# Gate projections of the GLA heads placed between GLA readouts, head norms and state updates, in place of the value projections

## Chip, cores and metric

The kernel runs as one program on the eight cores of one Trainium2 chip (two dies of four cores). Time is device microseconds of the slowest core, from launch to end; lower is better.

## What is computed

One layer of a streaming encoder on a prompt of 1024 frames and on 16 new frames of each of eight running streams, all in float32. Cut to what the change touches:

```python
gq, gk, gv, gr, glr, mq, mk, mv, mo, mi, mf = split(rmsnorm(x) @ w_in)
o_g, S_new = gla(gq, gk, gv, log_a, S0)          # S_t = diag(a_t) S_{t-1} + k_t^T v_t; o_t = q_t S_t
o_g = head_rmsnorm(o_g, gla_norm) * silu(gr)     # gate of the GLA heads
h_m, C, n, m = mlstm(mq, mk, mv, i_pre, log_f, C0, n0, m0)
h_m = head_rmsnorm(sigmoid(mo) * h_m, m_norm)    # gate of the mLSTM heads
x = x + concat(o_g, h_m) @ w_out
x = x + conv_ffn(rmsnorm(x))                     # 2816 wide
```

There are 4 GLA heads (key 64, value 128) and 4 mLSTM heads (128). The states after the last frame are outputs too.

## The kernel before, in words

Each core owns a window of T = 146 columns: 16 frames of its own stream, 2 of halo and 128 prompt frames. Up to about 200 us it also works over all 896 earlier prompt frames, to have the recurrent states in front of its window. From there on everything is on the window alone.

Every projection is a unit of 128 output features: eight float32 matmuls of 128x128 weights on 146 columns, which the trace shows as 16 matmul records on L513. Its weights (512 KB) come through a ring of 8 slots, loaded by SyncE in the order of `STREAM`; the load of a unit waits until the unit eight places ahead is done (`wait_free`, L367). For a `gv` unit it waits also for the last `prefix_s`, because `prefix_s` multiplies the same weights with a summed prefix to give the GLA state in front of the window. The unit's place in `PROJ` decides its place in `STREAM` and which of four PSUM banks it uses.

The order of work on all engines is one list written by hand in `schedule()`. Each engine walks the list and does its own part of each step, strictly in that order, with semaphores between engines:

- `mm x`, `evac x`: TensorE multiplies unit x (L513), VectorE scales it out of PSUM (L1174). `gv` are the GLA values, `gr` the GLA gates, `mo` the mLSTM gates.
- `mixed_m h`: readout of mLSTM head h (L709 to L712), then five VectorE steps. `mixed_g p`: readout of a pair of GLA heads (L723 to L728); it needs the turned values (`turn`, `turn_late` of gv) and `prefix_s`.
- `head_sum kind p`: ScalarE squares a pair of heads, TensorE sums them (L733), VectorE adds epsilon and takes a reciprocal (L1353, L1354). `head_root`: ScalarE square root (L804). `head_scale`: VectorE writes two heads into the mixed output (L1367), for GLA after a product with the gate (L1366).
- `state_m h`, `state_g p`: state updates, small matmuls (L751 to L753, L741 to L743), some with only 16 or 18 rows.
- `sigmoid gr`: ScalarE sigmoid of all gates, VectorE product with the gates themselves (L1277). `warm`: a dummy square root on one element, which makes ScalarE load the table with the root.
- `mm_first out0` to `out3` (L524): the mLSTM half of the first four output units; `mm out0` to `out3` (L513): their GLA half.
- Small matmuls share PSUM banks in a ring (`Ring`); a step waits until the step that had its bank last has been read.

`mm_first` waits for the four mLSTM heads of the mixed output, and `mm out0` for one GLA head after the other:

```python
if x == "out0":
    pe.wait_ge(sem("mixed"), n + 1)
```

Of the kernel before, what the change touches and what calls it, by code (L numbers as in the profile page):

```python
# [39 lines left out]
H = 4  # L40
# [22 lines left out]
def span(w):  # L63
# [12 lines left out]
SPLIT = [u for g in GROUPS for u in g]  # L76
WBUF = GK + GATES
PROJ = ("gk0", "gk1", "gate", "gq0", "gq1", "mv0", "mv1", "mv2", "mv3", "mk0", "mk1", "mk2", "mk3",
        "mq0", "mq1", "mq2", "mq3", "mo0", "mo1", "mo2", "mo3", "gr0", "gr1", "gr2", "gr3", "gv0", "gv1", "gv2", "gv3")
JOBS = list(PROJ) + [f"out{d}" for d in range(KD)] + [f"{x}{f}" for f in range(NF) for x in ("ffg", "ffu")] \  # L80
    + [f"down{d}" for d in range(KD)]
JOB = {x: i for i, x in enumerate(JOBS)}
# [12 lines left out]
def schedule():  # L95

    pre = lambda g, i: [("pre", g, i)]
    own = lambda x: [("mm", x), ("evac", x)]
    split = lambda x: [("split", x)]

    o = [("warm",), ("window",), ("mm", "gk0")] + split("gk0") + [("mm", "gk1")] + split("gk1") + [("mm", "gate")] + split("gate")
    o += [("xp", 0), ("mm", "gq0"), ("xp", 1), ("xp", 2), ("norm1",)] + pre(0, 0) + [("evac", "gk0"), ("xp", 3)] + pre(0, 1)
    o += [("evac", "gk1"), ("xp", 4)] + pre(0, 2) + [("evac", "gate"), ("xp", 5)] + pre(0, 3) + [("xp", 6)] + pre(0, 4)
    o += split("mv0") + pre(0, 5) + split("mv1") + pre(0, 6)
    o += [("evac", "gq0")] + own("gq1") + own("mv0") + own("mv1") + [("xn", i) for i in range(NP)]

    o += [("prefix_rstd",)] + pre(1, 0) + split("mv2") + pre(1, 1) + [("gates_turned", 0), ("gates_turned", 1)]
    o += split("mv3") + pre(1, 2)
    for i in range(NP):
        o += [("decay_z", i)] + (pre(1, 3 + i // 2) if i % 2 else [])  # L110
    o += [("decay_logs",)] + pre(1, 6) + own("mv2") + own("mv3") + split("mk0") + split("mk1") + pre(2, 0) + pre(2, 1) + pre(2, 2)
    for i in reversed(range(NP)):
        o += [("suffix", i)] + (pre(2, 3 + (5 - i) // 2) if i in (5, 3) else [])
    o += [("total",)] + pre(2, 5) + [("largest",)] + pre(2, 6) + [("largest_spread",)]

    o += own("mk0") + own("mk1") + split("mk2") + split("mk3") + pre(3, 0) + [("window_zeros",)]
    o += pre(3, 1) + [("decay_w", 0), ("decay_w", 1)] + pre(3, 2) + [("window_gates",)] + pre(3, 3) + [("window_rows",)]
    o += pre(3, 4) + [("decay_window",)] + pre(3, 5) + pre(3, 6)
    o += own("mk2") + own("mk3") + [("row_weights",), ("levels", 0)] + pre(4, 0) + pre(4, 1) + [("levels", 1)]
    o += [x for i in range(2, NP) for x in pre(4, i)]  # L120

    o += [("prefix_end",), ("zeros",), ("kg_split",), ("xu", 0), ("xu", 1), ("level_keys",)] + own("mq0") + own("mq1")
    o += own("mq2") + own("mq3") + [("level_queries", 0)] + [("prefix_c", h) for h in range(H)] + [("prefix_over",)]

    u = lambda i: [("u", i)] + ([("xu", i + 2)] if i + 2 < NP else [])
    o += u(0) + [("turn", "mv"), ("turn_late", "mv"), ("row_columns",), ("level_queries", 1)] + u(1) + [("turn", "mk"), ("turn_late", "mk"), ("turn_gk",)]
    o += u(2) + [("rows_spread", h) for h in range(2)] + u(3) + [("rows_spread", h) for h in range(2, H)] + u(4) + [("weights",)]
    o += [("key_query", h) for h in range(2)] + u(5) + [("key_query", h) for h in range(2, H)] + u(6)
    scores = [("score", l, p) for l in range(NL + 1) for p in range(2)]
    o += [("u_turned",)] + scores[0:4]  # L130
    for i in range(4):
        o += own(f"mo{i}") + scores[4 + 4 * i:8 + 4 * i]

    o += [("sigmoid", "mo")]
    for i in range(4):
        o += own(f"gr{i}") + [("mixed_m", i)]
    o += [("sigmoid", "gr"), ("warm",)] + [x for i in range(4) for x in own(f"gv{i}")] + [("head_sum", "m", 0), ("head_sum", "m", 1)]
    o += [("prefix_s", h) for h in range(2)] + [("turn", "gv"), ("turn_late", "gv")] + [("prefix_s", h) for h in range(2, H)] + [("head_root", "m", 0), ("head_root", "m", 1)]
    o += [("head_scale", "m", 0), ("head_scale", "m", 1), ("state_m", 0), ("state_m", 1)] + [("mixed_g", p) for p in range(2)]
    o += [("state_m", 2), ("head_sum", "g", 0), ("head_sum", "g", 1), ("head_root", "g", 0), ("head_root", "g", 1), ("state_m", 3)]  # L140
    o += [("head_scale", "g", 0), ("head_scale", "g", 1)]
    o += [("ffn",)] + [("mm_first", f"out{d}") for d in range(4)] + [("state_g", p) for p in range(2)]
    for d in range(4):
        o += [("mm", f"out{d}"), ("evac", f"out{d}")]
    o += [("state_out", p) for p in range(2)] + [("states_out",)]
    for d in range(4, KD):
        o += own(f"out{d}")
    for f in range(NF):
        o += [("mm", f"ffg{f}"), ("mm", f"ffu{f}")] + ([("norm2",)] if f == 0 else [])
        o += [("evac", f"ffg{f}"), ("conv", f), ("evac", f"ffu{f}")] + ([("gated", f - 1)] if f else [])  # L150
    o += [("gated", NF - 1), ("warm",), ("conv_out",)]
    for d in range(KD):
        o += own(f"down{d}")
    return o + [("norm3",)]
# [76 lines left out]

def build(nc, a, o):
    order = schedule()
    over = order.index(("prefix_end",))
    misc = Ring([(x, MISC_OWNER[x[0]], MISC_BANKS + (PRE_BANKS if n > over else ())) for n, x in enumerate(order) if x[0] in MISC_OWNER])
# [1302 lines left out]
```

How the kernel before makes its waits and increments, by code:

```python
    def __call__(self, ins, name=None):  # L199
        name = name or self.step
        self.n[name] = self.n.get(name, 0) + 1
        ins.then_inc(self.sem(name), 1)
        self.eng.wait_ge(self.sem(name), self.n[name])
# [120 lines left out]
        def wait_loaded(eng, x):  # L324
            eng.wait_ge(sem(f"slot_in{slot_of(x)}"), 16 * (PLACE[x] // SLOTS + 1))
# [1 line left out]
        def wait_filled(eng, name):  # L327
            eng.wait_ge(sem("misc_filled"), misc.filled(name))
# [1 line left out]
        def wait_phase(eng, *names):  # L330
            for n, v in names:
                eng.wait_ge(sem(n), v)
# [9 lines left out]
            def wait_free(x):  # L342
                kind, i = x
                if kind == "xp":
                    sp.wait_ge(sem("x_lo"), i + 1)
                elif kind == "xn":
                    sp.wait_ge(sem("xn_squared"), i + 1)
                elif kind == "xu":
                    sp.wait_ge(sem("u_summed"), i + 1)
                elif i < len(PROJ):
                    if JOBS[i] in SPLIT:
                        sp.wait_ge(*split_wait(JOBS[i]))
                    if JOBS[i].startswith("gv"):
                        sp.wait_ge(sem("misc_filled"), misc.filled(("prefix_s", H - 1)))
                    sp.wait_ge(sem("own_done"), i + 1)
                elif i < JOB["down0"]:
                    sp.wait_ge(sem("own_done"), i + 1)
                else:
                    last = (8 * (i - JOB["down0"]) + 7) // NF
                    sp.wait_ge(sem("own_done"), JOB["down0"] + last + 1)
```

## Time and profile before

| what | value |
|---|---|
| runs | 429.48, 431.66, 478.4 us; median 431.66 |
| span of the profiled execution (slowest core, 5) | 429.2 us; no time of its own beside the span is given |
| span of cores 0 to 7 | 428.3, 426.3, 420.9, 429.0, 420.7, 429.2, 429.0, 427.7 us |
| mean granted TensorE clock of cores 0 to 7 | 0.972, 0.975, 0.990, 0.972, 0.991, 0.971, 0.977, 0.973 |
| busy on core 5 | TensorE 95%, VectorE 48%, ScalarE 29%, GpSimd 16% |
| HBM | 67.16 MB read, 160 GB/s over the span |

The run of 478.4 us was in a disturbed state and is not compared. Shares are averages over stages; a granted clock of 1.00 is 2.4 GHz and 0.50 is 1.2 GHz. "Busy" TensorE says that matmuls are under way, not that they run at the full clock.

### The profile page before, as it was taken

The numbers are of one execution on the slowest core, as the hardware profiler recorded it, in microseconds if no ns is written. First come the engines' busy times: TensorE is split into PE (matmuls) and PEld (weight loads), VectorE is DVE, ScalarE is ACT, GpSimd is POOL, SyncE is SP. The second block draws the span as 40 slices with busy tenths as digits, with TensorE's granted clock in tenths as the row PEclk, the third lists the DMA queues.
The fourth block names the chain that finished last, engine by engine and source line by source line (L and its number), as shares of the span: only waits on it lengthen the run. The fifth ranks groups of instructions, "written<-read, shape, count | busy, mean of one in ns | idle before, by whom it ended". The sixth has DMA issues, their size and how long they took to land.

```text
span 429.2 us, 7767 instructions; the slowest of 8 cores (420.7 to 429.2 us)
## 1 busy us (share of the span) xinstructions
PE 407.8 (95%) x3090; PEld 392.8 (91%) x3090; DVE 204.7 (48%) x447; ACT 124.2 (29%) x244; POOL 67.7 (16%) x61
## 2 busy tenths in 40 slices
PE   1989989999999999989999999999999999999992
PEld 1989989999999999979889997899999999999992
DVE  1775254353356037995655553565455455420003
ACT  2445851842346451634011122022000000021110
POOL 1994000002000039560000000050000000000000
PEclk9989999999999999998999995899999999999997
DMA  7988393300302027342334014099978888866811
GB/s 201 333 258 218 101 289 117 98 2 0 99 2 90 10 49 256 103 144 97 130 119 129 20 37 161 5 263 341 303 273 260 256 274 261 268 203 214 328 71 56
DMA packets 20217, 69.09 MB, mean 161 GB/s; under 512 B 2706, under 2 KB 3510, under 8 KB 20182
## 3 DMA queue, kind: packets, MB, share of 16 engines
q1 hardware_dynamic: 18918, 66.77, 48.7%
q0 software_dynamic: 688, 1.22, 0.9%
q10 hardware_dynamic: 576, 0.61, 0.7%
q8 instruction: 25, 0.41, 0.4%
q14 instruction: 10, 0.08, 0.1%
HBM read 67.16 MB, written 1.43 MB: 160 GB/s over the span
## 4 chain that ended last, share of the span: by engine, by line
PE 83%; DVE 8%; DMA 3%; POOL 3%; ACT 1%; issue 1%; ACTq 0%; DVEq 0%; POOLq 0%; SPq 0%
PE banks L513 35%; PE banks L498 10%; PE banks L539 7%; PE banks L540 7%; PE banks L541 7%; DMA xw<-in_xw 2%; DVE m_qx L1260 2%; PE banks L627 2%; POOL ring L400 2%; PE banks L524 1%; DVE m_qx L1261 1%; PE banks L693 1%; DMA ring<-in_xn 1%; POOL a_ks L394 1%; PE banks L711 1%
## 5 line engine op out<-in xcount | busy, mean ns | idle before, releaser
L513 PE MATMUL banks<-hw,ring 128*128 128x146 f32 x1168 | 152.1, 291 | 9.0 <-DMA ring<-in_w 9.0
L513 PEld LDWEIGHTS banks<-hw,ring 128*128 128x128 f32 x1168 | 149.5, 193 | 9.2 <-DMA ring<-in_w 9.0
L539 PE MATMUL banks<-p_w_hi,p_hT_hi 128*128 128x256 f32 (+1 forms) x280 | 82.0, 293 | 1.9 <-ACT p_gt L841 1.9
L540 PE MATMUL banks<-p_w_lo,p_hT_hi 128*128 128x256 f32 (+1 forms) x280 | 80.0, 286 | 0.0
L541 PE MATMUL banks<-p_w_hi,p_hT_lo 128*128 128x256 f32 (+1 forms) x280 | 79.6, 284 | 0.0
L539 PEld LDWEIGHTS banks<-p_w_hi,p_hT_hi 128*128 128x128 f32 x280 | 53.4, 191 | 2.4 <-ACT p_gt L841 2.1
L540 PEld LDWEIGHTS banks<-p_w_lo,p_hT_hi 128*128 128x128 f32 x280 | 53.4, 191 | 0.2
L541 PEld LDWEIGHTS banks<-p_w_hi,p_hT_lo 128*128 128x128 f32 x280 | 53.4, 191 | 0.0
L498 PE MATMUL banks<-f_hid,ring 128*128 128x146 f32 x352 | 44.0, 287 | 0.0
L498 PEld LDWEIGHTS banks<-f_hid,ring 128*128 128x128 f32 x352 | 43.9, 189 | 0.0
L1020 ACT ACTIVATE f_ge<-f_c 128x146 f32<-128x146 f32 x22 | 7.1, 325 | 71.8 <-DVE f_c L1409 71.8
L1185 DVE TENSOR_TENSOR xw<-banks,xw 128x146 f32<-128x146 f32 x8 | 2.5, 309 | 40.3 <-PE banks L498 40.3
L427 POOL TENSOR_TENSOR ring_lo<-ring,i_x 128x1024 fp32r<-128x1024 f32 x7 | 18.4, 2624 | 8.9 <-ACT i_x L903 8.8
L1180 DVE TENSOR_TENSOR f_g<-banks,f_rstd 128x146 f32<-128x146 f32 x22 | 6.8, 309 | 26.0 <-PE banks L513 26.0
L1055 DVE TENSOR_TENSOR p_w_lo<-ring,p_w_hi 128x1024 fp32r<-128x1024 f32 (+2 forms) x12 | 15.3, 1271 | 7.1 <-ACT p_w_hi L819 6.9
L616 PE MATMUL banks<-i_kg,i_x 128*128 128x256 f32 x56 | 17.6, 315 | 0.0
L849 ACT ACTIVATE a_ks<-banks,wsr 128x128 f32<-128x128 f32 x28 | 10.3, 368 | 25.0 <-PE banks L541 24.5
L1409 DVE SCALAR_TENSOR_TENSOR f_c<-f_g,taps,f_c 128x146 f32<-128x146 f32 x44 | 16.3, 371 | 1.6
L617 PE MATMUL banks<-l_kg,i_x 128*128 128x256 f32 x56 | 16.4, 293 | 0.0
L618 PE MATMUL banks<-i_kg,ring_lo 128*128 128x256 f32 x56 | 16.3, 291 | 0.0
L1060 DVE TENSOR_TENSOR p_hT_lo<-ring,p_hT_hi 128x1024 fp32r<-128x1024 f32 x7 | 13.4, 1911 | 6.0 <-ACT p_hT_hi L823 5.9
L400 POOL TENSOR_TENSOR ring<-ring,cols 128x1024 f32<-128x1024 f32 x7 | 16.0, 2320 | 0.1
(322 smaller groups left out, 510.2 us busy)
## 6 DMA issues: line engine op xcount, KB each, us to landing
ring<-in_w SPq DMA_DIRECT2D x103, 512.0 KB, 4.8
ring<-in_xn SPq DMA_DIRECT2D x14, 512.0 KB, 4.9
ring<-in_xp SPq DMA_DIRECT2D x7, 512.0 KB, 9.7
m_masks<-in_masks SPq DMA_DIRECT2D x1, 657.0 KB
xw<-in_xw SPq DMA_DIRECT2D x1, 292.0 KB, 3.5
xw<-in_xw ACTq DMA_DIRECT2D x1, 292.0 KB, 8.0
out_y<-f_y SPq DMA_DIRECT2D x2, 146.0 KB, 2.0
out_y<-f_y ACTq DMA_DIRECT2D x2, 146.0 KB, 2.3
```

Source lines behind the costliest of these rows:

```text
L400: pool.tensor_tensor(x, x, cols[:, K_N1:K_N1 + KD].unsqueeze(2).to_broadcast([P, KD, P]), ALU.mult).then_inc(sem("x_gained"), 1)
L427: G(pool.tensor_tensor(ring_lo[:, n, :], ring[:, n, :], hi["x"][:, i % 2, :].bitcast(F32), ALU.subtract), "xu_lo")
L498: u = pe.matmul(out, ring[:, slot_of(("w", JOB["down0"] + n // 8)), n % 8 * P:(n % 8 + 1) * P], ff["hid"][:, f, :], start=f == 0, stop=f = ...
L513: u = pe.matmul(out, ring[:, slot_of(("w", j)), k * P:(k + 1) * P], mov[:, k, :], start=n == 0, stop=n == KD - 1)
L539: pe.matmul(out, x_hi, w_hi, start=k == 0, stop=False)
L540: pe.matmul(out, x_hi, w_lo, start=False, stop=False)
L541: u = pe.matmul(out, x_lo, w_hi, start=False, stop=k == KD - 1)
L616: pe.matmul(to, x_hi, kg_hi, start=i == 0 and k % 2 == 0, stop=False, skip_group_check=True)
L617: pe.matmul(to, x_hi, kg_lo, start=False, stop=False, skip_group_check=True)
L618: u = pe.matmul(to, x_lo[:, at], kg_hi, start=False, stop=i == NP - 1, skip_group_check=True)
L1055: V(dve.tensor_tensor(lo, src, hi.bitcast(F32), ALU.subtract), "w_lo" if n == len(parts) - 1 else None)
L1409: V(dve.scalar_tensor_tensor(out=c, in0=g[:, f, j:j + T], scalar=taps[:, f, j:j + 1], in1=c, op0=ALU.mult, op1=ALU.add), "convolved" if j ...
```

## The change

The list of units swaps the four `gr` and the four `gv`. In the schedule the `gv` units now alternate with the mLSTM readouts, as the `gr` units did. `prefix_s` and the turning of the values follow at once. The four `gr` units stand one by one between the GLA readouts, the head sums and two of the state updates. Two mLSTM state updates (`state_m` 2 and 3) move behind `mm_first` and in front of `state_g`. `sigmoid gr` stands behind `gr3`, and a second `warm` behind it, since the first now loads the root's table before the mLSTM heads' norm.

```diff
-        "mq0", ..., "mo3", "gr0", "gr1", "gr2", "gr3", "gv0", "gv1", "gv2", "gv3")
+        "mq0", ..., "mo3", "gv0", "gv1", "gv2", "gv3", "gr0", "gr1", "gr2", "gr3")
...
     o += [("sigmoid", "mo")]
     for i in range(4):
-        o += own(f"gr{i}") + [("mixed_m", i)]
-    o += [("sigmoid", "gr"), ("warm",)] + [x for i in range(4) for x in own(f"gv{i}")] + [("head_sum", "m", 0), ("head_sum", "m", 1)]
-    o += [("prefix_s", h) for h in range(2)] + [("turn", "gv"), ("turn_late", "gv")] + [("prefix_s", h) for h in range(2, H)] + [("head_root", "m", 0), ("head_root", "m", 1)]
-    o += [("head_scale", "m", 0), ("head_scale", "m", 1), ("state_m", 0), ("state_m", 1)] + [("mixed_g", p) for p in range(2)]
-    o += [("state_m", 2), ("head_sum", "g", 0), ("head_sum", "g", 1), ("head_root", "g", 0), ("head_root", "g", 1), ("state_m", 3)]
-    o += [("head_scale", "g", 0), ("head_scale", "g", 1)]
-    o += [("ffn",)] + [("mm_first", f"out{d}") for d in range(4)] + [("state_g", p) for p in range(2)]
+        o += own(f"gv{i}") + [("mixed_m", i)]
+    o += [("warm",), ("prefix_s", 0), ("prefix_s", 1), ("turn", "gv"), ("turn_late", "gv"), ("prefix_s", 2), ("prefix_s", 3)]
+    o += own("gr0") + [("head_sum", "m", 0), ("head_sum", "m", 1), ("mixed_g", 0)]
+    o += own("gr1") + [("head_root", "m", 0), ("head_root", "m", 1), ("head_scale", "m", 0), ("head_scale", "m", 1)]
+    o += [("mixed_g", 1), ("state_m", 0)] + own("gr2") + [("head_sum", "g", 0), ("head_sum", "g", 1), ("state_m", 1)]
+    o += own("gr3") + [("sigmoid", "gr"), ("warm",), ("ffn",)] + [("mm_first", f"out{d}") for d in range(4)]
+    o += [("head_root", "g", 0), ("head_root", "g", 1), ("head_scale", "g", 0), ("head_scale", "g", 1)]
+    o += [("state_m", 2), ("state_m", 3)] + [("state_g", p) for p in range(2)]
     for d in range(4):
         o += [("mm", f"out{d}"), ("evac", f"out{d}")]
```

## Rows read from the trace of the kernel before

**Rows 1.** The page: granted clock in 40 slices of 10.7 us, and the chain by engine
```profile
PEclk9989999999999999998999995899999999999997
...
PE 83%; DVE 8%; DMA 3%; POOL 3%; ACT 1%; issue 1%; ACTq 0%; DVEq 0%; POOLq 0%; SPq 0%
```

**Rows 2.** Cores: span from first to last instruction and mean granted clock
```profile
core 2: 420.9 us, clock 0.990
...
core 5: 429.2 us, clock 0.971
core 6: 429.0 us, clock 0.977
```

**Rows 3.** Windows of core 5: stretch, length, busy time (count) by engine, clock, DMA
```profile
255.00:260.00 5.00, 5.00 (x23) 3.85 (x21) 2.24 (x7) 0.41 (x1) 0.00 (x0) 0.73 0.84 257
260.00:265.00 5.00, 5.00 (x16) 3.86 (x16) 0.94 (x3) 1.31 (x3) 0.00 (x0) 0.50 0.40 164
...
270.00:275.00 5.00, 5.00 (x30) 4.25 (x29) 3.39 (x11) 0.28 (x1) 0.00 (x0) 0.91 0.00 0
```

**Rows 4.** TensorE of core 5 in order: start, length, line, operands, count
```profile
253.19 0.39 PE L751 MATMUL banks<-b_mv,b_mk 128*128 128x129 f32 x2
...
267.21 6.05 PE L524 MATMUL banks<-o_mix,ring 128*128 128x146 f32 x32
273.10 0.59 PE L741 MATMUL banks<-b_gv,b_gk 128*128 128x256 f32 x2
...
276.37 12.24 PE L513 MATMUL banks<-o_mix,ring 128*128 128x146 f32 x96
```

**Rows 5.** TensorE of core 2, same work, in order of time
```profile
250.81 0.39 PE L751 MATMUL banks<-b_mv,b_mk 128*128 128x129 f32 x2
...
252.82 0.52 PE L723 MATMUL banks<-m_sc,b_gv 128*128 128x146 f32 x2
...
255.04 0.49 PE L723 MATMUL banks<-m_sc,b_gv 128*128 128x146 f32 x2
...
258.54 1.22 PE L733 MATMUL banks<-o_sq,ones_h 128*128 128x292 f32 x4 [0.19 <-ACT o_sq L1000]
...
260.55 4.25 PE L524 MATMUL banks<-o_mix,ring 128*128 128x146 f32 x32
264.64 0.59 PE L741 MATMUL banks<-b_gv,b_gk 128*128 128x256 f32 x2
...
267.91 12.24 PE L513 MATMUL banks<-o_mix,ring 128*128 128x146 f32 x96
```

**Rows 6.** TensorE of core 6, first and last piece of the same work
```profile
254.10 0.39 PE L751 MATMUL banks<-b_mv,b_mk 128*128 128x129 f32 x2
...
274.45 12.24 PE L513 MATMUL banks<-o_mix,ring 128*128 128x146 f32 x96
```

**Rows 7.** TensorE of core 5 while gate projections and mLSTM readouts alternate
```profile
220.51 0.41 PE L709 MATMUL banks<-h_sw,ones 128*128 128x146 f32 x2
...
222.86 2.24 PE L513 MATMUL banks<-hw,ring 128*128 128x146 f32 x16
```

**Rows 8.** ScalarE of core 5 around the second sigmoid and its table
```profile
235.55 1.28 ACT L892 ACT_TABLE_LOAD   x1
236.84 0.20 ACT L892 ACTIVATE small<-ones 1x1 f32<-1x1 f32 x1
```

**Rows 9.** VectorE of core 5: one head root's inputs, one scaled head
```profile
244.96 0.46 DVE L1353 TENSOR_SCALAR s_rh<-banks 128x292 f32<-128x292 f32 x1 [0.18 <-PE banks L733]
245.45 1.98 DVE L1354 RECIPROCAL s_rh<-s_rh 128x292 f32<-128x292 f32 x1
...
271.07 0.37 DVE L1367 SCALAR_TENSOR_TENSOR o_mix<-o_og,cols,s_rh 128x146 f32<-128x146 f32 x1
```

**Rows 10.** SyncE's queue, 200 to 300 us: what its issues waited for, us, times
```profile
SPq L367 <- PE banks L627: 15.0, 1, 15.0
```

**Rows 11.** DMA issues, 215 to 300 us: queue, count, size, median us to landing
```profile
ring<-in_w SPq DMA_DIRECT2D x22, 512.0 KB, 7.0
```

More of the change, by code:

```diff
@@ L78 @@
 PROJ = ("gk0", "gk1", "gate", "gq0", "gq1", "mv0", "mv1", "mv2", "mv3", "mk0", "mk1", "mk2", "mk3",
-        "mq0", "mq1", "mq2", "mq3", "mo0", "mo1", "mo2", "mo3", "gr0", "gr1", "gr2", "gr3", "gv0", "gv1", "gv2", "gv3")
+        "mq0", "mq1", "mq2", "mq3", "mo0", "mo1", "mo2", "mo3", "gv0", "gv1", "gv2", "gv3", "gr0", "gr1", "gr2", "gr3")
 JOBS = list(PROJ) + [f"out{d}" for d in range(KD)] + [f"{x}{f}" for f in range(NF) for x in ("ffg", "ffu")] \
```

## The prediction

> **What bounds the kernel now.** I read the page's slices and its chain first [rows 1]. TensorE carries 83% of the chain and no other engine more than 8%, so a change outside TensorE counts only where it makes TensorE wait. The line of the granted clock has 9 in nearly every slice, and one 5 with an 8 beside it, at 257 to 279 us, in the stretch that the change touches.
>
> The cores come next [rows 2]. Core 5, the slowest, has 429.2 us at a mean clock of 0.971, core 2 has 420.9 at 0.990. So the same program differs by 8 us between cores, and the clock goes with it. Then the windows of core 5 [rows 3]: from 255 to 275 us TensorE is busy in all of 5.00 us of each window, yet its clock is 0.73, 0.50 and 0.91. TensorE is not idle there; it is slow. The level is the lower one, 1.2 GHz.
>
> What this costs is read by following one piece of work, from the first `state_m` (L751) to the first GLA half of an output unit (L513 on o_mix), on three cores. Core 2, which never falls there, needs 267.91 - 250.81 = 17.10 us [rows 5]. Core 5 needs 276.37 - 253.19 = 23.18 [rows 4], so it loses 6.08. Core 6 needs 274.45 - 254.10 = 20.35 [rows 6] and loses 3.25. A window's mean clock c means 2 x (1 - c) of it at the low level: on core 5 that is 2.7 us of the first window, all of 260 to 270, and 0.9 of the last, 13.6 in all [rows 3], the window left out there at 0.50 too. A microsecond at the low clock thus costs 6.08 / 13.6 = 0.45.
>
> What TensorE did before it fell, at 260 - 2.7 = 257.3: from 253.19 on, 4.1 us of `state_m` and `mixed_g`, matmuls of few rows or few columns, each behind a weight load [rows 3, 4]. The clock came back at 270 + 0.9 = 270.9, 3.7 us after the dense matmuls of L524 began at 267.21 [rows 3, 4]. That cores 2 and 4 (mean clock 0.990 and 0.991) never fell here in the same order shows that whether a core falls is partly luck of timing, not a property of the order alone.
>
> **The change part by part.** TensorE's instructions are the same in kind and number, only their order differs, so at the full clock the work costs the same. Three things can differ: the clock, waits, and transfers.
>
> *The clock in the middle.* Before, `state_m` twice (2.01 us), `mixed_g` twice (2.22 each, 252.82 to 255.04), a third `state_m`, the head sums and a fourth follow one another: 9.7 us from 250.81 to 260.55 with no projection between [rows 5]. Now a `gr` unit stands after `prefix_s` and head sums, after the first `mixed_g`, after `mixed_g` with one `state_m` (2.22 + 1.0 = 3.2 us), and after head sums with one `state_m`. The nearest row is the stretch in which projections and mLSTM readouts already alternate: 222.86 - 220.51 = 2.35 us of small matmuls, then a unit [rows 7]; there the page's clock stays at 9 [rows 1]. The longest new gap between units is 3.2 us, so a fall there is possible but not likely. I put the gain at the whole loss of this stretch, 6.1 on core 5 and 3.25 on core 6; the other end is nothing.
>
> *The clock in the tail.* Two `state_m` now join the two `state_g` in front of `out0`: 2.01 + (267.91 - 264.64 = 3.27) = 5.3 us of small matmuls in one piece [rows 5]. That is longer than the 4.1 us before the fall of core 5. Lower end: the `state_g` pair alone ran at the full clock on core 2, so 0. If it falls as the tail ends, the way back takes 3.7 us of dense work as on core 5, and costs 3.7 x 0.45 = 1.7. If it falls inside, the rest of the tail is slow too; the nearest row for that is core 6, whose one short fall cost 3.25 [rows 6], the upper end. I take 1.7 to 3.2 for most cores, since a piece of this kind made six of the eight fall before.
>
> *Waits of TensorE.* Count from the start of the GLA head sums on TensorE. `gr3` ends 1.05 + 0.96 + about 2.05 = 4.0 us later (258.54 to 260.55 for the first two; a unit is 16 records, half of the 32 that L524 does in 4.09 [rows 5]). VectorE starts on the head sums about 0.8 us after TensorE, takes 2 x (0.46 + 1.98) and gaps = 5.0 [rows 9], one `state_m` (0.75), and scales `gr3` at 6.9, behind all that. `mm_first out3` needs that bank at 4.0 + 3 x 1.02 = 7.1: hidden, by 0.2. Then ScalarE: table 1.28 [rows 8], sigmoid 0.69, table 1.28 and dummy 0.20 [rows 8], two roots of 0.45. That is 3.9, or 4.2 with gaps, so 11.1. VectorE then multiplies and scales four heads, 0.31 + 0.37 each [rows 9], the first pair after the first root: the last head is ready near 13.9. TensorE reaches `out0` at 4.0 + 4.09 + 5.3 = 13.4 and needs the last head 0.75 later, at 14.1. So the two added table loads, 2.6 us, lie beside `mm_first` and the tail. Their cover is 0.2 us wide; with a low clock in the tail it is wider. Cost 0, upper end 1. The first chain, of the mLSTM norm, has more than 8 us of cover between its sums and `mm_first`. The 0.19 us wait of core 2 before the GLA head sums [rows 5] goes, since `gr2` now stands there.
>
> The Trainium skill (ScalarE: Activation LUTs, What ACT_TABLE_LOAD costs) adds a drain to each load and counts about 2.66 us a switch. Here the next activation starts 0.01 us after the load [rows 8], so the trace has 1.28. By the page the two switches would cost 2.8 us more, and `out0` would wait 2.6.
>
> *Transfers.* SyncE waited 15.0 us, once, for `prefix_s` (L627) to free the first value slot [rows 10]. That wait now stands in front of the loads of `out0` to `out3` rather than `out4` to `out7`. `prefix_s` ends about 16 us before `mm_first`, and a load lands in 7.0 us at the median [rows 11], so it is hidden by 9 us. `out4` to `out7` are asked for as each `gr` unit ends, `out7` last; about 9.4 us remain to `out0` and 10 more to its own turn. Behind them in the queue stand the FFN loads, which wait for `out0` as before. Cost 0. GpSimd's order does not change. VectorE has `state_m` 2 and 3 (1.5 us) just ahead of the first output units' evacuation, a delay of about 1 us; those banks are needed only 4 us later. Cost 0.
>
> **The sum.** On core 5: 429.2 - 6.1 + (1.7 to 3.2) = 424.8 to 426.3. On core 6: 429.0 - 3.25 + (1.7 to 3.2) = 427.5 to 429.0. Core 6 had reached the stretch later than the others, so it now sets the end: 428.2. Each run differs in which core is late and which falls, so I take 427.7. The two undisturbed runs have a mean of 430.6, 1.4 above the profiled span. Together: 429.1, rounded to 429.0 us, 0.6% under the median.
>
> **The rivals.**
> *The clock holds throughout.* For it: the alternating stretch [rows 7], and `state_g` at full clock [rows 5]. Against: the 5.3 us tail. Core 6 then gives 425.8 and, if no core comes late, core 5 gives 423.1: with 1.4, 424.5 to 427.2. Chance 0.22.
> *The order does nothing for the clock.* Falls move, but cost what they did: 430.6. The Trainium skill (TensorE: Matmul & The Clock Gate, HAM oscillation) lets the clock fall after TensorE was idle between bursts; by that rule neither order loses anything and the change is worth 0. The trace disagrees: clock 0.50 with 5.00 of 5.00 us busy [rows 3]. Chance 0.15.
> *Slower: `out0` waits for the gates.* Mechanism: sigmoid and both tables stand behind `gr3` and VectorE's two reciprocals, and everything from `out0` on waits. It decides once that chain is over 0.2 us longer than counted. With 2 to 3 us of waiting, an idle TensorE also falls to the low clock in the tail at full price: core 6 at 429.0 + 3, with 1.4 about 433.4; a second fall in the 3.2 us gap adds 1.7: 435. For it: cover of 0.2. Against: every length in the chain is measured. Chance 0.13.
>
> **How the numbers follow.** Forecast 0.50, at 429.0. The range of 80% takes in the first two rivals but for an extreme and stops inside the last: 425.0 to 432.5. About 2% of 431.66 is what a measurement of this kernel can tell, so faster means under 423.0 and slower over 440.3. Even the clock held throughout ends above 423.0 unless the late cores vanish: faster 0.05. Slower needs 9 us, more than the last rival gives: 0.03. Same 0.92.
>
> **What would show it.** The granted clock on most cores should be 1.00 from the mLSTM readouts to `mm_first`, with a shorter fall in `state_m`, `state_g` or the first output units. TensorE should show no idle time before `out0` beyond 0.5 us. The first `state_m` should no longer stand at the head of ten microseconds of small matmuls. I am wrong if the fall stays between the `gr` units, if L513 on o_mix waits for VectorE's L1367, or if SyncE's wait on L627 reaches `mm_first`.

## The result, and the profile after

| | before | after |
|---|---|---|
| median of 5 runs each | 431.66 us | 455.12 us |
| lowest and highest run | 429.48, 478.4 | 453.55, 455.61 |
| ratio after to before, 95% interval | | 1.0554 [1.0518, 1.0591] |

The change is 5.5% slower. I had forecast 429.0 and a range up to 432.5. The ratio leaves out executions in which only some cores had a low granted clock (456.7 and 478.4 of before, 453.55 of the changed kernel), but for the changed kernel the low clock is the effect itself, and its other four runs (453.66 to 455.61) have it on all eight cores.

The page of the changed kernel, the slices of the granted clock on its slowest core, core 2, then the spans and mean clocks of all cores in the same execution (453.55 us):

```profile
PEclk9999999999999999999999978888888888888887
```

```profile
core 0: 445.9 us, clock 0.921
core 1: 445.5 us, clock 0.922
core 2: 451.7 us, clock 0.915
core 3: 451.2 us, clock 0.918
core 4: 426.8 us, clock 0.983
core 5: 419.4 us, clock 0.990
core 6: 449.6 us, clock 0.921
core 7: 450.4 us, clock 0.920
```

Against [rows 1, 2], the 5 of slice 25 is gone, as forecast. A 7 stands in slice 24, a short fall to 0.50 of core 2 from 265.6 to 272.4 us, and from there to the end the line has 8. Cores 4 and 5 have no such stretch: 426.8 us, and 419.4 on core 5, where it was 429.2 [rows 2]. The other six took 445 to 452. Cores 2, 3, 6 and 7 have the low stretch from 277 to 279 us on; cores 0 and 1 had theirs earlier, from 162 to 321 us.

Windows of core 3, one of the four (stretch, length, busy time and count by engine, clock, DMA):

```profile
270.00:275.00 5.00, 5.00 (x40) 4.89 (x40) 4.32 (x14) 0.98 (x3) 0.72 (x2) 1.00 0.44 116
275.00:280.00 5.00, 5.00 (x37) 5.00 (x37) 4.29 (x14) 0.84 (x3) 1.35 (x4) 0.87 1.02 301
280.00:285.00 5.00, 5.00 (x36) 5.00 (x35) 1.27 (x5) 0.80 (x3) 3.45 (x7) 0.81 0.96 319
360.00:400.00 40.00, 40.00 (x269) 40.00 (x269) 13.80 (x42) 4.52 (x11) 0.58 (x1) 0.81 0.64 199
435.00:440.00 5.00, 5.00 (x36) 5.00 (x35) 0.31 (x1) 0.75 (x2) 0.44 (x1) 0.81 0.00 0
440.00:445.00 5.00, 2.60 (x19) 2.19 (x18) 1.63 (x3) 0.74 (x2) 0.00 (x0) 1.00 0.00 0
```

The clock is 0.81, a level between the two that I had reckoned with. The window from 275 has 0.87, so it began (1 - 0.87) / 0.19 x 5 = 3.4 us before 280, at 276.6, and it ended at 440: 163.4 us in all. At 0.81 a dense matmul stream loses 0.19 of its time: 163.4 x 0.19 = 31 us. Core 3 is 451.2 - 419.4 = 31.8 us longer than core 5. On this core one stretch at one clock level is the whole slowdown.

TensorE of core 3, where the new order shows:

```profile
249.26 2.24 PE L514 MATMUL banks<-hw,ring 128*128 128x146 f32 x16
...
254.49 2.26 PE L514 MATMUL banks<-hw,ring 128*128 128x146 f32 x16
...
258.52 2.26 PE L514 MATMUL banks<-hw,ring 128*128 128x146 f32 x16
260.62 4.27 PE L525 MATMUL banks<-o_mix,ring 128*128 128x146 f32 x32
264.73 0.38 PE L752 MATMUL banks<-b_mv,b_mk 128*128 128x129 f32 x2
...
266.74 0.70 PE L742 MATMUL banks<-b_gv,b_gk 128*128 128x256 f32 x2
...
270.11 13.36 PE L514 MATMUL banks<-o_mix,ring 128*128 128x146 f32 x96
```

(Lines are one higher than in the kernel before.) The units `gr1` to `gr3` stand apart, `mm_first` takes 4.27 us at the full clock where it took 6.05 on core 5 before [rows 4], and `out0` starts at 270.11 without a wait, 6.3 us earlier than there. In front of it lie the 5.38 us of `state_m` 2, 3 and the two `state_g`, which I call light work: matmuls with few rows or few columns. What follows from `out0` on is dense. Six and a half microseconds after `out0` began, the clock was 0.81.

The gates, ScalarE of core 3:

```profile
263.65 1.28 ACT L947 ACT_TABLE_LOAD   x1 [8.56 <-DVE m_grT L1175]
264.95 0.69 ACT L947 ACTIVATE h_sig_r<-m_grT 128x584 f32<-128x584 f32 x1
265.65 1.28 ACT L893 ACT_TABLE_LOAD   x1
```

### The profile page after: what moved, and what is told of

It reads as the page before. It is cut to its first block, busy times and chain, and to the rows that moved or that the text cites. A ratio compares the mean times of both kernels' runs of the same rounds, so it can differ in the third digit from the quotient of the medians.

```text
span 451.7 us, 7770 instructions; the slowest of 8 cores (419.4 to 451.7 us)
## 1 busy us (share of the span) xinstructions
PE 430.6 (95%) x3090; PEld 415.4 (92%) x3090; DVE 204.6 (45%) x447; ACT 127.0 (28%) x247; POOL 67.8 (15%) x61
## 4 chain that ended last, share of the span: by engine, by line
PE 83%; DVE 9%; DMA 2%; POOL 2%; ACT 1%; issue 1%; ACTq 0%; DVEq 0%; POOLq 0%; SPq 0%
PE banks L514 38%; PE banks L499 12%; PE banks L540 6%; PE banks L541 6%; PE banks L542 6%; DVE m_qx L1261 2%; PE banks L628 2%; DMA xw<-in_xw 2%; POOL ring L401 1%; DVE m_qx L1262 1%; DVE p_hT_lo L1061 1%; PE banks L694 1%; POOL a_ks L395 1%; PE banks L525 1%; DMA ring<-in_xn 1%
## 5 line engine op out<-in xcount | busy, mean ns | idle before, releaser
L514 PE MATMUL banks<-hw,ring 128*128 128x146 f32 x1168 | 170.0, 313 | 8.1 <-DMA ring<-in_w 8.1
L514 PEld LDWEIGHTS banks<-hw,ring 128*128 128x128 f32 x1168 | 166.8, 212 | 8.5 <-DMA ring<-in_w 8.1
L499 PE MATMUL banks<-f_hid,ring 128*128 128x146 f32 x352 | 52.5, 322 | 0.0
L499 PEld LDWEIGHTS banks<-f_hid,ring 128*128 128x128 f32 x352 | 52.4, 221 | 0.0
```

The costliest lines, as they stand in the source:

```text
L499: u = pe.matmul(out, ring[:, slot_of(("w", JOB["down0"] + n // 8)), n % 8 * P:(n % 8 + 1) * P], ff["hid"][:, f, :], start=f == 0, stop=f = ...
L514: u = pe.matmul(out, ring[:, slot_of(("w", j)), k * P:(k + 1) * P], mov[:, k, :], start=n == 0, stop=n == KD - 1)
```

## The experiments

All runs were timed beside the kernel before on the same chip, on four chips which I call A, B, C and D. The first set of four kernels ran on chip A, the second on B, the third on C, the fourth on D, the last two kernels on B again. The kernel before had 432.14, 431.75, 433.17, 432.34 and 431.78 us in them. It has one or two pairs of cores at a low clock itself now and then: in 3 of 25 runs on A, none of 14 on B, 3 of 7 on C, 1 of 13 on D. A was used in the first set only, so what was seen on A and not on B can be the chip or the time. The "tail" is the light work between `mm_first` and `out0`. In the expectations, A: the slow stretch at 0.50 kept the level of 0.81 away, and comes with its end; B: the swap itself (units, table loads); C: the long tail; D: the chip or the moment; E: one uninterrupted light stretch with dense work right behind it; F: the total of light time.

| kernel | chip | middle; light (idle) ahead of the dense stretch | us (runs) | 0.81 in |
|---|---|---|---|---|
| e1_gates_together | A | light; 3.3 | 431.25 (10) | no core |
| e2_short_tail | A | gates between; 3.3, waits 0.7 | 430.12 (9) | one pair in 1 run |
| e3_rest | A | gates between; 5.3 (6.4) | 435.78 (6) | 4 cores in 1 run |
| e4_before_filled | A | filled; 3.3 | 432.05 (10) | no core |
| a1_changed_again | B | gates between; 5.3 | 455.74 (4) | all cores |
| a2_one_state_in_tail | B | gates between; 4.3 | 466.48 (5) | 4 to 8 cores |
| a3_tail_split | B | gates between; 2.0, dense 1.1, 3.3 | 450.35 (4) | 0 to 2 pairs |
| a4_before_long_tail | B | light; 5.3 | 460.82 (4) | all, once 6 |
| b1_short_tail_pause | C | gates between; 3.3 (2.0) | 457.65 (6) | all cores |
| b2_before_ffn_pause4 | C | as before; (4.0) ahead of `ffg8` | 476.39 (6) | 4 to 8 cores |
| b3_before_ffn_pause12 | C | as before; (11.4) ahead of `ffg8` | 474.87 (6) | 6 to 8 cores |
| c1_states_spread | C | gates between; 1.6, 1.6, waits 1.1 | 453.14 (4) | 2 or 3 pairs |
| d1_all_spread | D | gates between; pieces of 1.0 to 1.6 | 425.38 (4) | no core |
| d2_short_tail_no_wait | D | gates between; 3.3, wait 0.2 | 454.03 (6) | 1 or 2 pairs |
| d3_short_tail_long_pause | D | gates between; 3.3 (6.4) | 461.54 (4) | all, once 6 |
| d4_before_ffn_pause1 | D | as before; (1.5) ahead of `ffg8` | 434.65 (11) | one pair in 4 runs |
| f1_rest_again | B | as e3 | 462.07 (4) | all cores |
| f2_short_tail_again | B | as e2 | 456.83 (5) | 3 or 4 pairs |

A pair is cores 0 and 1, 2 and 3, 4 and 5 or 6 and 7: in the records of the profiled executions both of a pair took the level together. The column counts all pairs whose mean clock shows the level, also those that took it long before the tail. The profiled executions have such pairs: cores 0 and 1 of the changed kernel from 162 us (they ended at 445.9 and 445.5), of a3 from 16 us (436.6 and 437.1), and of b1, b2 and b3 from some 160 us. Such a pair ends earlier than most that took the level behind the tail (446 to 461 in a1, a3 and a4), at the same mean clock of 0.91 to 0.93. By this the pairs that ended at 436 to 444 in e2, c1, d2 and d4 took it early too, but their traces were not kept.

**e1_gates_together.** The four `gr` units in their new place but three of them together, the light stretch in the middle and the tail as before:

```diff
-    o += own("gr0") + [("head_sum", "m", 0), ("head_sum", "m", 1), ("mixed_g", 0)]
...
+    o += own("gr1") + own("gr2") + [("head_root", "m", 0), ("head_root", "m", 1), ("head_scale", "m", 0), ("head_scale", "m", 1)]
+    o += own("gr3") + [("sigmoid", "gr"), ("warm",), ("state_m", 0), ("state_m", 1)] + [("mixed_g", p) for p in range(2)]
+    o += [("state_m", 2), ("head_sum", "g", 0), ("head_sum", "g", 1), ("head_root", "g", 0), ("head_root", "g", 1), ("state_m", 3)]
...
+    o += [("ffn",)] + [("mm_first", f"out{d}") for d in range(4)] + [("state_g", p) for p in range(2)]
```

> The changed kernel with its gr units standing together again, right after prefix_s, so that state_m, mixed_g, state_m, head sums and state_m follow one another without a projection, as before the change. Theory A (the granted clock of 0.81 comes because the cores no longer have their slow stretch at 0.50 in this place): the fall to 0.50 near 254 to 271 us is back on most cores, no 0.81, time about 430 us, ratio 1.00. Theory B (the swap of gv and gr in the weight stream and the second pair of table loads are to blame): 0.81 remains, 450 to 455 us. Theory C (the 5.3 us of small matmuls ahead of out0 and the step to dense ones behind them): no 0.81 either, since the tail is state_g alone, 430 us.

Measured: ratio 0.9982 [0.9962, 1.0003]. On chip A, swapping the projections costs nothing; see below for what that chip can tell.

**e2_short_tail and f2_short_tail_again.** `state_m` 2 and 3 out of the tail, between the halves of `prefix_s`:

```diff
-    o += [("warm",), ..., ("prefix_s", 2), ("prefix_s", 3)]
+    o += [("warm",), ..., ("state_m", 2), ("prefix_s", 2), ("state_m", 3), ("prefix_s", 3)]
...
-    o += [("state_m", 2), ("state_m", 3)] + [("state_g", p) for p in range(2)]
+    o += [("state_g", p) for p in range(2)]
```

> The changed kernel with state_m 2 and 3 moved out of the tail, to between the halves of prefix_s; only the two state_g, 3.3 us, stand before out0. Theory A: no core falls to 0.50 anywhere from 200 to 290 us, and 0.81 still comes for about 160 us: 450 to 455 us. Theory C: no 0.81, and no fall: 421 to 425 us. Theory B: 450 to 455 us.

> The same kernel as e2_short_tail: 3.3 us of light work ahead of out0 and 0.7 us of waits in it, 430.1 us. If that wait of 0.7 us is what kept 0.81 away where d2_short_tail_no_wait had it on some pairs, this one gives 429 to 431 us again. If the first set was quieter than the later ones, whatever the order, this one gives 450 to 456 us with 0.81 on one or more pairs of cores, as d2 and c1 did.

Measured: on chip A 0.9966 [0.9946, 0.9986], on chip B 1.0597 [1.0568, 1.0626]. The same kernel is at the time of before on one chip and 6% over it on another. On A, too, it missed the 421 to 425 us expected: in the profiled execution all eight cores fell to 0.50 for 2 to 7 us between 266 and 279 us, around the short tail and the waits behind it. The windows of core 3, the run on A and then the run on B:

```profile
300.00:400.00 100.00, 100.00 (x804) 100.00 (x803) 39.78 (x120) 10.64 (x29) 1.95 (x4) 1.00 0.78 257
```

```profile
300.00:400.00 100.00, 100.00 (x670) 100.00 (x669) 40.16 (x120) 8.69 (x24) 0.58 (x1) 0.81 0.65 212
```

The reader sees TensorE busy in all of both windows, with 804 records in one and 670 in the other. Even within one execution on B cores differ:

```profile
core 3: 453.6 us, clock 0.917
core 4: 424.6 us, clock 0.985
core 5: 427.4 us, clock 0.981
```

**e3_rest and f1_rest_again.** The changed kernel with TensorE waiting 6.36 us between the last `state_g` and `out0`, for 40 memsets of one column on GpSimd:

```diff
+    o += ... [("state_g", p) for p in range(2)] + [("rest",)]
...
+            def rest():
+                pool.wait_ge(sem("misc_filled"), misc.filled(("state_g", 1)))
+                for n in range(40):
+                    G(pool.memset(small[:, 28:29], 0.0), "rested")
...
+            def rest():
+                pe.wait_ge(sem("rested"), 40)
```

> The changed kernel with a rest of TensorE of some 5 to 10 us between state_g and out0, while GpSimd runs 40 small memsets one after another. The clock goes to 0.50 and comes back in the output units. Theory A: 0.81 is gone; the time is 424 to 428 plus the rest and about 1.7 us, so 432 to 440 us. Theories B: 0.81 remains, 460 us. Theory C: a step from rest to dense matmuls is there still, 0.81 remains, 460 us.

> The same kernel as e3_rest, which had light work of 5.3 us and then 6.4 us without matmuls ahead of out0, and 435.8 us. d3_short_tail_long_pause, with less light work and the same pause, had 461.5. If the two differ by what they do, this one gives 433 to 437 us again, with no core at 0.81. If the four kernels of the first set ran on a chip, or at a time, in which the level of 0.81 was hardly granted at all, and the pause behind light work brings it elsewhere, this one gives 458 to 465 us with 0.81 from about 281 us on most cores.

Measured: 1.0064 [1.0018, 1.0109] on A, 1.07 [1.0683, 1.0718] on B, with 0.81 on all cores from 282 to 287. The pause is no cure, and the sets differ by the chip or the time. The last column for chip A therefore says little of the other chips: e1 and e4 clear their orders on A alone.

**e4_before_filled.** The kernel before with three units of dense matmuls, result unused, among the `mixed_g`, so that its light middle is broken up:

```diff
-    ... ("state_m", 0), ("state_m", 1)] + [("mixed_g", p) for p in range(2)]
+    ... ("state_m", 0), ("state_m", 1), ("fill", 1), ("mixed_g", 0), ("fill", 2), ("mixed_g", 1), ("fill", 3)]
```

> The kernel before, with three extra dense groups of eight 128x146 matmuls (2.03 us each, their result unused) between state_m 1, the two mixed_g and state_m 2, so that the clock stays at 1.00 there. Theory A: 0.81 appears in the old order too; 431 - 6 + 6 + 25 = about 456 us. Theories B and C: no 0.81, 429 to 432 us.

Measured: 1.0018 [0.9992, 1.0044]. The 0.50 near 255 to 271 was gone, three fills of 2.0 us cost about what it had cost, and no core took 0.81. On chip A the end of the slow stretch did not bring the level. Whether it would elsewhere was not run.

**a1_changed_again.** The changed kernel itself.

> The changed kernel, nothing edited, in one session with the three below. None of the four kernels before showed 0.81 on both dies, so the theory that 0.81 comes with the absence of a slow stretch has fallen. Theory C (the 5.3 us tail of small matmuls in front of out0, which only this order has): 0.81 on nearly all cores again, 450 to 456 us. Theory D (0.81 is a matter of the chip or the moment, not of the order): 427 to 431 us, with 0.81 in no more than one run in ten, as in the kernel before.

Measured: 1.0547 [1.052, 1.0575], all cores at 0.81 from 277 to 280, for 160 to 164 us, also those that were at 0.50 until 273 to 276. The result repeats.

**a2_one_state_in_tail and a3_tail_split.** One `state_m` moved out of the tail, and the last `mm_first` moved into it:

```diff
-    o += [("state_m", 2), ("state_m", 3)] + [("state_g", p) for p in range(2)]
+    o += [("state_m", 3)] + [("state_g", p) for p in range(2)]
```

```diff
+    o += [("state_m", 2), ("state_m", 3), ("mm_first", "out3")] + [("state_g", p) for p in range(2)]
```

> The changed kernel with state_m 2 out of the tail, between the halves of prefix_s; state_m 3 and the two state_g remain, 4.3 us. Theory C: in between, 0.81 in some runs or none. Theory D: 427 to 431 us, no 0.81.

> The changed kernel with mm_first of out3 (1.02 us of dense matmuls) between state_m 3 and state_g 0: the same instructions, the tail in two pieces of 2.0 and 3.3 us. Theory C: no 0.81, and fewer falls to 0.50: 425 to 430 us. Theory D: the same time as a1.

Measured: a2 had 454.19 and 454.73 in the two runs in which all cores had the level once (1.0524 [1.0492, 1.0557]) and 466 to 482 in the others, in which two cores had mean clocks of 0.82 to 0.86, lower than one stretch gives; their traces were not kept. A microsecond less of tail does not take the level away. a3 had 428.60 in a run without the level and 450.2 to 452.2 with it on one or two pairs, of which one had it from 16 to 174 us, ahead of the tail. Cutting the tail in two makes it rarer than in a1, beside it on the same chip.

**a4_before_long_tail.** The kernel before, order and projections untouched, but for `state_m` 2 and 3, put into its tail:

```diff
-    o += [("state_m", 2), ("head_sum", "g", 0), ..., ("head_root", "g", 1), ("state_m", 3)]
+    o += [("head_sum", "g", 0), ..., ("head_root", "g", 1)]
...
+    o += [("ffn",)] + [("mm_first", f"out{d}") for d in range(4)] + [("state_m", 2), ("state_m", 3)] + [("state_g", p) for p in range(2)]
```

> The kernel before with only state_m 2 and 3 moved behind mm_first, in front of state_g, so that it has the same tail of 5.3 us as the changed one; the gates and values stay as before. Theory C: 0.81 on most cores in the old order too, about 455 us. Theory D, or that the tail needs the interleaved gates ahead of it: no 0.81, 427 to 432 us.

Measured: 1.0674 [1.0646, 1.0702]. The slices of the clock on its slowest core:

```profile
PEclk9989989999999999999999777888888888888888
```

and windows of its core 3, whose `out0` began at 272.33:

```profile
275.00:280.00 5.00, 5.00 (x37) 5.00 (x37) 2.83 (x10) 1.30 (x4) 1.16 (x3) 0.88 0.75 239
280.00:285.00 5.00, 5.00 (x42) 5.00 (x41) 3.77 (x13) 0.72 (x3) 2.03 (x5) 1.00 0.85 297
285.00:290.00 5.00, 5.00 (x37) 5.00 (x36) 0.78 (x3) 0.58 (x2) 2.44 (x5) 0.84 0.92 324
```

This is the cleanest edit of the runs: two steps of 1 us each moved behind `mm_first`, no projection touched, and 29 us more. The level needs neither the swap nor the gates between. Every core had also been at 0.50 in its light middle, so such a stretch does not keep 0.81 away, as theory A had it. In the profiled execution six cores took the level 8 to 13 us after `out0` began. Cores 0 and 1 had it from some 268.5 us, still inside the tail and 6 to 8 us after their `mm_first` began: for them the tail cannot be the cause. What stands ahead of that `mm_first` is the light middle, in which the head sums also waited 1.1 us for ScalarE, having lost the cover of one `state_m`. Which lull counted for this pair was not separated.

**b1_short_tail_pause and d3_short_tail_long_pause.** e2 with a pause of 2.0 and of 6.4 us ahead of `out0` (12 and 40 memsets), to ask whether idle time acts as light work does:

> e2_short_tail (only the two state_g before out0) with TensorE idle for about 2 us between state_g and out0, as long as the two state_m took that had been there; GpSimd's 12 small memsets hold it. Theory C1 (what counts is a light stretch of some 4 to 5 us on all cores and dense matmuls right behind it, whatever fills it): 0.81 for 160 us on most dies, 450 to 456 us. Theory C2 (it is the state_m matmuls themselves in that place): none, 430 to 433 us.

> b1_short_tail_pause with 40 instead of 12 memsets: TensorE idle for about 6.4 us rather than 2.0 between state_g and out0. It asks why e3_rest had no 0.81. If a long pause lets the clock go to 0.50 on every core and the dense work begins at half power: none, 433 to 436 us. If e3 was without it for another reason: 0.81 as in b1 and b3, 460 us.

TensorE of core 3 in b1, the last light matmul and `out0` behind the pause:

```profile
265.44 0.59 PE L749 MATMUL banks<-b_gv,b_gk_s 16*128 16x256 f32 x2
268.02 7.16 PE L519 MATMUL banks<-o_mix,ring 128*128 128x146 f32 x36 [1.99 <-POOL small L440]
```

Measured: 1.0602 [1.0573, 1.0631] and 1.0668 [1.0622, 1.0714], with 0.81 from 279 to 283 on most cores of b1 (on cores 0 and 1 already from 160) and from 281 to 285 on all of d3. Two more runs of b1 had 490 and 491 us, with two or four cores at mean clocks of 0.81 to 0.82. Idle time acts as light work does, and the `state_m` are not needed.

**b2, b3 and d4: a pause in the FFN.** The kernel before with TensorE waiting 4.02, 11.35 and 1.52 us ahead of `ffg8`, in the middle of dense work, far from all light work:

```diff
+        o += [("rest",)] if f == 8 else []
```

> The kernel before with TensorE idle for about 4 us once, in the middle of the dense FFN, ahead of ffg8. Theory C1: 0.81 comes some 7 us behind the pause and lasts to the end, 105 us at 0.81, so about 432 + 4 + 20 = 456 us. Theory C2, or that it takes something special at out0: 432 + 4 + up to 2 for the lower clock, 436 to 438 us.

> The same with a pause of about 11 us. After it the clock comes back from 0.50 over some microseconds. Theory C1 with a soft return (as e3_rest suggests): no 0.81, 432 + 11 + 2 = 445 us. If any pause does it: 0.81 behind it, 463 us. Theory C2: 445 us.

> The kernel before with a pause of TensorE of about 1.5 us in the middle of the FFN, ahead of ffg8 (b2 had 4.0 us and 0.81 in every run). Theory E: too short, 433 to 435 us with 0.81 no more often than in the kernel before. If any pause in dense work on all cores does it: 453 to 455 us.

The pause and the windows of core 4 in b2:

```profile
322.67 5.54 PE L519 MATMUL banks<-hw,ring 128*128 128x146 f32 x29 [4.02 <-POOL small L440]
```

```profile
325.00:330.00 5.00, 5.00 (x35) 5.00 (x35) 2.03 (x6) 0.33 (x1) 0.00 (x0) 0.83 0.36 116
330.00:335.00 5.00, 5.00 (x42) 5.00 (x41) 2.33 (x7) 0.32 (x1) 0.00 (x0) 0.99 0.81 230
335.00:340.00 5.00, 5.00 (x35) 5.00 (x35) 2.26 (x7) 0.33 (x1) 0.00 (x0) 0.81 0.75 245
```

and the same place on core 3 of d4:

```profile
322.74 5.50 PE L519 MATMUL banks<-hw,ring 128*128 128x146 f32 x42 [1.52 <-POOL small L440]
```

```profile
325.00:330.00 5.00, 5.00 (x43) 5.00 (x42) 2.86 (x9) 0.33 (x1) 0.00 (x0) 1.00 0.61 205
...
335.00:340.00 5.00, 5.00 (x42) 5.00 (x42) 2.65 (x8) 0.34 (x2) 0.00 (x0) 1.00 0.82 292
```

Measured: with the wait of 4.02 us the median is 476.39 (455.0 to 497.3). In the profiled execution cores 0 and 1 took the level twice, from 160 us, ahead of the pause, and again behind it; the other six took it behind the pause alone and ended at 450.5 to 455.5, against 429.2 for the slowest of before [rows 2]. The wait of 1.52 us has 1.0042 [1.0018, 1.0065] in the runs without 0.81, and one pair at 0.92 mean clock in the four others (440.6 to 443.5). These pairs ended at 436 to 442, where those of b2 that took the level behind the pause ended at 450 to 456, so that the short pause is probably not what gave it to them. b3 has 1.077 [1.0662, 1.0879] in the two runs in which all cores had the level once. So neither the tail nor its matmuls are special: a lull of some microseconds, with dense work right behind it, is enough on chip C. The clock goes to 0.81 some 8 to 12 us after the dense work resumes. One reservation: chip C gave the kernel before a low clock in 3 of 7 runs, on cores 0 to 3, without any pause. What ties the level to the pause is its onset right behind it on all eight cores.

**c1_states_spread, d1_all_spread, d2_short_tail_no_wait.** Three ways to keep the new order and break the tail up. c1 is e2 with the two `state_g` between the `mm_first`; d2 is e2 with `state_m` 1 moved behind `gr3`, which leaves the tail of 3.3 us but shortens the wait behind it; d1 spreads everything:

```diff
-    o += own("gr3") + [("sigmoid", "gr"), ("warm",), ("ffn",)] + [("mm_first", f"out{d}") for d in range(4)]
+    o += own("gr3") + [("sigmoid", "gr"), ("warm",), ("ffn",), ("mm_first", "out0")]
...
-    o += [("state_m", 2), ("state_m", 3)] + [("state_g", p) for p in range(2)]
+    o += [("state_m", 2), ("mm_first", "out1"), ("state_g", 0), ("mm_first", "out2"), ("state_m", 3), ("mm_first", "out3"), ("state_g", 1)]
```

> e2_short_tail with the two state_g put between the mm_first of out1, out2 and out3, so that no light stretch is over 2 to 3 us from the mLSTM readouts to the FFN. All theories C: no 0.81, and no fall to 0.50 behind 200 us: out0 starts at about 267.5 us, 422 to 427 us, ratio 0.98 to 0.99. If a core-wide high load without any slow stretch is what brings 0.81 (theory A, once more): 450 us.

> The changed kernel with the same instructions in front of out0, but taken in turn: mm_first out0, state_m 2, mm_first out1, state_g 0, mm_first out2, state_m 3, mm_first out3, state_g 1. No light piece is over 1.6 us and out0 waits for nothing. Theory E (0.81 follows when matmuls go dense at once after one stretch whose light or idle time is over some 4 us in one piece): none, 423 to 426 us. Theory F (the light time is summed over the ten microseconds or so in front of the dense work, or it is the order of the change as such): 0.81 as in c1_states_spread, 450 to 455 us.

> e2_short_tail with state_m 1 moved behind gr3, so that VectorE scales gr3 0.75 us earlier and out0 no longer waits 0.7 us for the last GLA head. The stretch before out0 is then as in e4_before_filled: four mm_first, two state_g (3.3 us), out0. Theory E: no 0.81, and fewer falls to 0.50 than in e2: 422 to 426 us, ratio about 0.985. Theory F: 0.81, 450 us, since the state_m before mm_first adds light time.

TensorE of core 7, the slowest of d1, and a window of it:

```profile
261.26 1.16 PE L525 MATMUL banks<-o_mix,ring 128*128 128x146 f32 x8
262.26 0.38 PE L752 MATMUL banks<-b_mv,b_mk 128*128 128x129 f32 x2
...
263.21 1.26 PE L525 MATMUL banks<-o_mix,ring 128*128 128x146 f32 x8
264.31 0.59 PE L742 MATMUL banks<-b_gv,b_gk 128*128 128x256 f32 x2
...
270.63 12.24 PE L514 MATMUL banks<-o_mix,ring 128*128 128x146 f32 x96
```

```profile
300.00:400.00 100.00, 100.00 (x804) 100.00 (x803) 38.87 (x117) 11.05 (x30) 2.39 (x5) 1.00 0.78 261
```

Measured: d1 has 425.38 us, 0.9825 [0.9795, 0.9855] of before. No core took 0.81 in any of its four runs, nor, in the profiled one, 0.50 between 200 and 414 us, while d3 beside it on the same chip had 0.81 nearly everywhere. It holds the same light work as the changed kernel (5.3 us), in four pieces, with no wait: the total of light time, theory F, is out, and so is theory A in its plain form, since d1 has no slow stretch either. Each of its four runs (425.06 to 425.72) is faster than every run of before beside it (431.10 and more), by 1.75% together. It was run on chip D alone, and the changed kernel itself never on D; d2 and d3 stand in for it there. c1 has its pieces short too but waits 0.42, 0.17, 0.24 and 0.23 us for the GLA heads inside `out0`, and two or three pairs had 0.81, in two of the runs one of them early by its end at 442 to 444. That waits join with the light work that they follow fits this, but c1 has both, and chip C gave the level readily, so it is not shown. d2 had it on one or two pairs in each run; in the profiled one the other six cores ended at 422.5 to 426.8.

**Taken together.** On each of the chips B, C and D the number of pairs grows with the lull ahead of dense work. On D: pieces of at most 1.6 us without a wait, none; 3.3 us, one or two; 3.3 us and a pause of 6.4, nearly all. On C: pieces with short waits, two or three; 3.3 us and a pause of 2.0, all. On B: 5.3 us cut in two, none to two; in one piece, all. One thing more counts. The kernel before has the same 3.3 us tail as f2 and on chip B none of its 14 runs was over 433, while f2 had 455 and more in all five. It differs from f2 in the swap, in the waits of f2 inside `out0` (some 0.7 to 0.9 us) and in what lies before: the long light middle with its stretch at 0.50. That stretch did not help a4, with its longer tail. e4, which would tell, ran on chip A only. So a lull with dense work behind it is shown as a cause, by a4 and b2 with it and d1 without; what else decides at 3.3 us is not settled. All lulls here came on all cores at nearly the same time; whether one on a single core would do it was not tried.

## Why the prediction was wrong

1. *The clock in the middle, a gain of 6.1 us on core 5.* Right. With the `gr` units apart no core of the profiled execution fell to 0.50 in the middle (cores 0 and 1 were at 0.81 there), and core 5, which kept 1.00 until 410 us, ended at 419.4 against 429.2 [rows 2]. That is 9.8 us less. Some 1.5 of the rest is a fall that core 5 had before at 190 to 200 us (3.4 us at 0.50, at the 0.45 of the prediction) and not now; the other 2 were not followed.
2. *The clock in the tail, 1.7 to 3.2 us.* This is the step that failed. That something would happen in those 5.3 us was right, and on cores 2, 4 and 6 the clock did fall to 0.50 around 265 to 276. But I priced the tail by the two levels of [rows 3] alone, with "the way back takes 3.7 us of dense work" as its end. The runs show a third level, 0.81, that follows when dense work resumes and stays for 160 us: 31 us, ten times my upper end. In the profiled execution it came behind the tail on four cores, and the two that had it from 162 us lost less; in the four other runs all eight cores have a mean clock of 0.91 to 0.93. With 6.1 off and 31 on, core 5's 429.2 becomes 454; the measured core 2 has 451.7.
3. *The sentence "at the full clock the work costs the same".* It held, but it made me count only clock losses inside the stretch that was moved. The loss lies in output units and FFN, whose instructions nobody touched. The slower rival, `out0` waiting for the gates, also ended at 435, and no rival had the clock fall behind the stretch. So the chance of 0.03 for slower came from the wrong list.
4. *Waits of TensorE, 0.* Right. On core 3 `gr3` was scaled at 263.26 and the last GLA head by 270.7; `out0` ran from 270.11 without a break and, by the 0.75 us of the prediction, needed that head near 270.86, so the cover of 0.2 us held as counted.
5. *The tables, 2 x 1.28, hidden.* Right. The load took 1.28 and the next activation began 0.02 us later (263.65, 264.95), no drain between.
6. *Transfers, 0.* Right: core 3 shows no wait of TensorE between 200 and 300 us. SyncE waited longer for `prefix_s`, which answers to [rows 10], but nothing came late for it:

```profile
SPq L368 <- PE banks L628: 23.7, 1, 23.7
```

The times of before had a clue. Of its five runs beside this result two were at 456.7 and 478.4, and I set the one that I saw aside as disturbed. On chips A, C and D, too, it has runs of 444 to 493 us with some cores at low clocks; in all it is 9 of 64 runs, against 9 of 9 of the changed kernel. Something existed that was worth 3 to 14%; I did not ask what an order does to how often it is granted.

The Trainium skill (TensorE: Matmul & The Clock Gate, Seeing it yourself) tells of a peak-current limiter that takes a whole die to 13/16 of the clock within some 5 to 20 us once three of its cores run dense matmuls, and holds it while the load lasts. The level agrees (0.81), and so does the delay (6.5 us on core 3, 8 to 12 us in b2). Three things don't, and the measurement decides: the kernel before and d1 ran dense matmuls on all eight cores at 1.00 from some 280 to 410 us ([rows 1], and the window of d1 above), the level came by pairs of cores instead of dies, and it ended after 160 us with the load still on (below). By that rule both kernels would have had 0.81 in their dense part, and the change would have cost nothing by it.

## What to carry to other kernels

Where all cores run dense matmuls, do not gather the small matmuls or waits of TensorE into one lull ahead of the dense stretch; put them between dense units in pieces, as d1 did, and look at the clock of the work *behind* the edit, which may lose ten times what the edit moves. Look at every core's granted clock first, and try a finding of this kind on more than one chip and more than once, as the same kernel was 430 us on one and 457 on another. A slow run that is set aside can be a price that the kernel is made to pay more often by an edit.

## What the runs showed of the chip

- A third level of the granted clock, 0.81, in stretches of about 158 to 164 us. It ends by itself: on core 0 of the profiled execution of the changed kernel it was on from 162 to 321 us, with 6.8 us at 0.50 in between, and the FFN then ran on at the full clock:

```profile
315.00:320.00 5.00, 5.00 (x36) 5.00 (x35) 2.24 (x7) 0.33 (x1) 0.00 (x0) 0.81 0.80 229
320.00:325.00 5.00, 5.00 (x40) 5.00 (x40) 2.12 (x7) 0.61 (x2) 0.00 (x0) 0.94 0.71 219
325.00:365.00 40.00, 40.00 (x323) 40.00 (x323) 20.30 (x60) 3.29 (x11) 0.00 (x0) 1.00 0.87 264
```

- That core took it at 162 us, in a part that the change did not touch. Why cores 0 and 1 do so in some executions is open. So the lull ahead of dense work is one way to the level and not the only one.
- Both cores of a pair get it at the same time, other pairs of the same die need not: in c1 cores 0, 1, 4 and 5 took 450.5 to 451.8 us, the other four 422.5 to 424.6.
- How readily it comes differs by the chip or the time, as e2 and f2, e3 and f1 show.
- In this kernel a TensorE that waits in dense work cost 2 us for a wait of 1.5 (d4) and some 22 for one of 4.0 (b2). An idle time of an engine on the critical path is not worth just its length here.
